# One copy of expert numbers for four groups, and one wait for a half of a row buffer, on GpSimd

**Profiler page.** How to read it: one execution, slowest core, us unless ns; L and a number is a source line. 1 busy time by engine, 2 the same in 40 slices (tenths; PEclk the granted TensorE clock), 3 DMA queues, 4 the chain that set the end, 5 groups by cost and what they waited for, 6 DMA issues and landing times.

```text
span 4701.6 us, 38570 instructions
## 1 busy us (share of the span) xinstructions
PE 3635.2 (77%) x9534; PEld 1681.4 (36%) x9534; DVE 2652.8 (56%) x6318; ACT 1086.7 (23%) x2432; POOL 2665.7 (57%) x2853
## 2 busy tenths in 40 slices
PE   8999997987887878787772896468866776776676
PEld 2444554433343334344341342234322222222222
DVE  1232113004887599997878768698854344444433
ACT  1344322001212254533331111012111111111111
POOL 0000000001887577778887767468777777777776
PEclk9999997998998888888785898689989888888888
DMA  7121221223999899999998888789999999999998
GB/s 265 58 65 51 67 63 29 78 71 142 357 345 324 295 337 327 335 345 339 348 338 286 327 329 313 259 296 353 335 334 357 334 350 336 334 343 345 339 333 299
DMA packets 475435, 1267.39 MB, mean 270 GB/s; under 512 B 56664, under 2 KB 186104, under 8 KB 472992
## 3 DMA queue, kind: packets, MB, share of 16 engines
q0 software_dynamic: 297888, 1084.10, 63.3%
q1 hardware_dynamic: 175680, 176.51, 12.0%
q10 hardware_dynamic: 1728, 5.24, 0.3%
HBM read 1250.85 MB, written 14.84 MB: 269 GB/s over the span
## 4 chain that ended last, share of the span: by engine, by line
POOL 31%; PE 28%; issue 19%; DVE 15%; DMA 4%; ACT 2%; POOLq 1%; SPq 0%; DVEq 0%; ACTq 0%
POOL vrows L700 16%; POOL urows L688 11%; PE bank_pa L781 7%; PE bank_pv L781 7%; DVE vsum L1491 5%; DVE urows L1450 3%; PE bank_xa L781 3%; POOL pad_p L667 2%; PE bank_xv L781 2%; POOL experts_now L681 2%; PE bank_o L803 1%; PE bank_xv L803 1%; DMA vrows<-in_expert_v,experts_now 1%; DMA urows<-in_expert_u,experts_now 1%; PE bank_s L853 1%
## 5 line engine op out<-in xcount | busy, mean ns | idle before, releaser
L1450 DVE CUSTOM_DVE_ANT_0 urows<-urows,h_tile 128x1024 f32<-128x1024 f32 x1024 | 1236.7, 1226 | 809.3 <-DMA urows<-in_expert_u,experts_now 781.3
L700 POOL DMA_INDIRECT vrows<-in_expert_v,experts_now x1024 | 1203.7, 1175 | 273.4 <-issue 238.1
L688 POOL DMA_INDIRECT urows<-in_expert_u,experts_now x1024 | 1112.1, 1086 | 307.1 <-issue 304.3
L781 PE MATMUL bank_pa<-hT,w 128*128 128x512 f32 x1792 | 835.2, 621 | 80.3 <-DMA w<-in_w_heads 39.9
L803 PE MATMUL bank_s<-vrows,vdiag 128*128 128x512 f32 x1024 | 555.5, 705 | 234.4 <-DMA vrows<-in_expert_v,experts_now 212.2
L716 POOL DMA_DIRECT2D h_tile<-h_tiles x2 | 1.3, 652 | 1113.6 <-DMA h_tiles<-region 1113.6
L803 PE MATMUL bank_o<-vrows,vdiag 128*128 128x512 f32 x768 | 450.7, 672 | 198.4 <-DMA vrows<-in_expert_v,experts_now 157.3
L781 PEld LDWEIGHTS bank_pa<-hT,w 128*128 128x128 f32 x1792 | 351.0, 200 | 532.9 <-issue 474.3
L1164 ACT ACTIVATE vdiag<-ident,weights 128x128 f32<-128x128 f32 x640 | 214.1, 392 | 1393.6 <-DVE weights L1468 1212.9
L1491 DVE SCALAR_TENSOR_TENSOR vsum<-vrows,weights,vsum 128x1024 f32<-128x1024 f32 x384 | 493.8, 1286 | 39.1 <-DMA vrows<-in_expert_v,experts_now 28.6
L803 PEld LDWEIGHTS bank_s<-vrows,vdiag 128*128 128x128 f32 x1024 | 226.1, 227 | 563.7 <-issue 450.9
(11 more groups left out here) (264 smaller groups left out, 3784.6 us busy)
## 6 DMA issues: line engine op xcount, KB each, us to landing
w<-in_w_heads SPq DMA_DIRECT2D x120, 512.0 KB, 6.7
w<-in_w_merge SPq DMA_DIRECT2D x48, 512.0 KB, 3.7
w<-in_w_query SPq DMA_DIRECT2D x32, 576.0 KB, 7.3
urows<-in_expert_u,experts_now POOLq DMA_INDIRECT x1024, 6.1
vrows<-in_expert_v,experts_now POOLq DMA_INDIRECT x1024, 6.3
urows<-in_w_ada SPq DMA_DIRECT2D x8, 1536.0 KB, 7.7
vrows<-in_w_ada SPq DMA_DIRECT2D x8, 1536.0 KB, 7.4
w<-in_w_out SPq DMA_DIRECT2D x16, 512.0 KB, 6.0
```

Source lines behind the costliest of these rows:

```text
L688: pool.indirect_dma_start(out=urows[:, h * GS + k, :], out_offset=None, in_=ins["expert_u"], in_offset=bass.IndirectOffsetOnAxis(ap=now[:, ...
L700: pool.indirect_dma_start(out=vrows[:, h * GS + k, :], out_offset=None, in_=ins["expert_v"], in_offset=bass.IndirectOffsetOnAxis(ap=now[:, ...
L781: mm = pe.matmul(out, lhsT(c), rhs(c), start=(c == 0), stop=(c == n - 1))
L1450: dve.tensor_tensor_reduce(urows[:, j, :], urows[:, j, :], h2_tile[:, b, :], 1.0, 0.0, ALU.mult, ALU.add, dots[:, p, k:k + 1]).then_inc(u_ ...
```

**Starting point.**

| what | before |
|---|---|
| median of three runs | 4699.75 us (4692.89 to 4710.6) |
| profiled execution, its own time | 4703.92 us |
| its span | 4701.6 us |
| TensorE busy | 3635.2 us, 77% |
| VectorE busy | 2652.8 us, 56% |
| GpSimd busy | 2665.7 us, 57% |
| V gathers, 1024, mean | 1175 ns |
| U gathers, 1024, mean | 1086 ns |
| fences, 512 by GpSimd, mean | 437 ns |
| bytes through the gather queue | 1084.10 MB of 1267.39 MB |

**Task.**

```python
def chunk(xc):                      # 128 tokens
    ...                             # routing: experts (128 x 8 x 16), softmaxed shares g
    u = jnp.take(expert_u, experts, axis=0)
    vv = jnp.take(expert_v, experts, axis=0)
    a = jax.nn.gelu(jnp.einsum('td,thkd->thk', xc, u), approximate=False) * g
    return jnp.einsum('thk,thkd->td', a, vv)
```

**Change tried.** GpSimd copied the expert numbers of one group (four columns) from `experts` to `now` before each U gather. Now it copies those of four groups (16 columns, a "quad") at once, into one of two sides of a `now` twice as large, and waits for that copy once. The waits for the four rows of a half of `urows` or `vrows` become one, for its last row. The loops on GpSimd go over two quads a turn, so that the side is a constant.

```diff
-        now = sb("experts_now", [P, 4, GS], U32)
+        now = sb("experts_now", [P, 2, 4, GS], U32)
...
-            def gather_u(tile, quad, r):
-
-                n, at, h, turn = 4 * quad + (tile * GPT + r), r % 4, r % 2, 2 * quad + (tile * GPT + r) // 2
-                pool.tensor_copy(now[:, at, :], experts[:, tile % 2, ds(4 * GS * quad + r * GS, GS)])\
-                    .then_inc(now_set, 1)
-                pool.wait_ge(now_set, n + 1)
-                for k in range(h * GS, (h + 1) * GS):
-                    pool.wait_ge(u_read[k], turn)
+            def numbers(tile, quad, side):
+
+                pool.tensor_copy(now[:, side, :, :].rearrange("p r k -> p (r k)"),
+                                 experts[:, tile % 2, ds(4 * GS * quad, 4 * GS)]).then_inc(now_set, 1)
+                pool.wait_ge(now_set, tile * (GPT // 4) + quad + 1)
+
+            def gather_u(tile, quad, r, side):
+
+                h, turn = r % 2, 2 * quad + (tile * GPT + r) // 2
+                pool.wait_ge(u_read[h * GS + GS - 1], turn)
                 fence()
                 for k in range(GS):
                     pool.indirect_dma_start(
                         out=urows[:, h * GS + k, :], out_offset=None, in_=ins["expert_u"],
-                        in_offset=bass.IndirectOffsetOnAxis(ap=now[:, at, k:k + 1], axis=0))\
+                        in_offset=bass.IndirectOffsetOnAxis(ap=now[:, side, r, k:k + 1], axis=0))\
                         .then_inc(u_in[h * GS + k], 16)
 
-            def gather_v(tile, quad, r):
+            def gather_v(tile, quad, r, side):
 
                 h, turn = r % 2, 2 * quad + (tile * GPT + r) // 2
-                for k in range(h * GS, (h + 1) * GS):
-                    pool.wait_ge(v_read[k], turn)
+                pool.wait_ge(v_read[h * GS + GS - 1], turn)
                 fence()
...
+            def first_three(tile, quad, side):
+                for r in range(3):
+                    gather_u(tile, quad, r + 1, side)
+                    gather_v(tile, quad, r, side)
...
-                    gather_u(tile, 0, 4)
-                    gather_v(tile, 0, 3)
-                    with pool.Fori(1, GPT // 4 - 1) as quad:
-                        for r in range(4):
-                            gather_u(tile, quad, r + 1)
-                            gather_v(tile, quad, r)
...
+                    numbers(tile, 1, 1)
+                    gather_u(tile, 1, 0, 1)
+                    gather_v(tile, 0, 3, 0)
+                    with pool.Fori(0, GPT // 8 - 1) as i:
+                        for b in range(2):
+                            quad = 2 * i + (b + 1)
+                            first_three(tile, quad, 1 - b)
+                            numbers(tile, quad + 1, b)
+                            gather_u(tile, quad + 1, 0, b)
+                            gather_v(tile, quad, 3, 1 - b)
```

More of the change, by code:

```diff
@@ L701, in gather_v @@
                         out=vrows[:, h * GS + k, :], out_offset=None, in_=ins["expert_v"],
-                        in_offset=bass.IndirectOffsetOnAxis(ap=now[:, r, k:k + 1], axis=0))\
+                        in_offset=bass.IndirectOffsetOnAxis(ap=now[:, side, r, k:k + 1], axis=0))\
                         .then_inc(v_in[h * GS + k], 16)
+            def first_three(tile, quad, side):
+                for r in range(3):
+                    gather_u(tile, quad, r + 1, side)
+                    gather_v(tile, quad, r, side)
             def own_loads(tile, s):
@@ L717, in _ @@
                 pool.wait_ge(listed, HEADS * s + 1)
[L718 to L721, removed]
+                numbers(tile, 0, 0)
+                gather_u(tile, 0, 0, 0)
+                first_three(tile, 0, 0)
                 pool.wait_ge(listed, HEADS * s + 2)
-                gather_u(tile, 0, 4)
+                numbers(tile, 1, 1)
+                gather_u(tile, 1, 0, 1)
@@ L740, in _ @@
-                gather_v(tile, HEADS - 1, 3)
+                gather_v(tile, 0, 3, 0)
+                with pool.Fori(0, HEADS // 2 - 1) as i:
+                    for b in range(2):
+                        head = 2 * i + (b + 1)
+                        first_three(tile, head, 1 - b)
+                        pool.wait_ge(listed, head + (HEADS * s + 2))
+                        numbers(tile, head + 1, b)
+                        gather_u(tile, head + 1, 0, b)
+                        gather_v(tile, head, 3, 1 - b)
@@ L742, in _ @@
+                gather_u(tile, HEADS - 1, 1, 1)
+                gather_v(tile, HEADS - 1, 0, 1)
+                gather_u(tile, HEADS - 1, 2, 1)
+                gather_v(tile, HEADS - 1, 1, 1)
+                for j in range(2):
+                    pool.wait_ge(record_out[j], 16 * HEADS * (s + 1))
+                tile_loads(tile + 1)
+                gather_u(tile, HEADS - 1, 3, 1)
+                gather_v(tile, HEADS - 1, 2, 1)
+                gather_v(tile, HEADS - 1, 3, 1)
                 for tile in range(NT * s + 1, NT * (s + 1)):
@@ L751, in _ @@
                     own_loads(tile, s)
-                    gather_u(tile, 0, 4)
-                    gather_v(tile, 0, 3)
-                    with pool.Fori(1, GPT // 4 - 1) as quad:
-                        for r in range(4):
-                            gather_u(tile, quad, r + 1)
-                            gather_v(tile, quad, r)
[L758 to L761, removed]
+                    numbers(tile, 1, 1)
+                    gather_u(tile, 1, 0, 1)
+                    gather_v(tile, 0, 3, 0)
+                    with pool.Fori(0, GPT // 8 - 1) as i:
+                        for b in range(2):
+                            quad = 2 * i + (b + 1)
[3 more added lines that the diff above has]
+                            gather_v(tile, quad, 3, 1 - b)
+                    first_three(tile, GPT // 4 - 1, 1)
+                    gather_v(tile, GPT // 4 - 1, 3, 1)
         @block.tensor
```

**Forecast.** The prediction took GpSimd's issue of gathers as the bound, with the DMA engines nearly one. It summed 50 us over the last 96 groups and 40 us over the earlier 160 to 90 us: 4610 us, range 4560 to 4690.

**After the run.** Run time went down by 2.3%.

The changed kernel takes 4590.38 us, median of four runs (4579.79 to 4592.04), beside 4696.32 us of the kernel before in the same session. The ratio is 0.9769, 95% interval 0.9751 to 0.9787: 2.3% faster, about 106 us. The profiled execution has a span of 4589.7 us against 4701.6 us.

A forecast was written before the change was run, and what follows sets the result against it.

The forecast's parts named there:

- GpSimd sets the pace in the last three tiles: Last 96 groups, without attention: GpSimd issues without a pause, 12.1 us a group; VectorE busy 41%, PE 71%.
- Most of the gain from the copies, little from the row waits: Gap ahead of the first U gather: 1.45 us with a copy, 0.35 us without; copy and row waits taken off together.
- 0.75 us of gap a group: Last 96 groups, gap before U gathers: 1.0 us off three of four groups, 72 us if nothing else stops it.
- The discount to 0.5 us: Last 96 groups: DMA engines, busy 0.94, would allow 0.7 us a group; 0.5 us counted instead of 0.75.
- 50 us late, 40 us early: Gain of 0.5 us a group in the last 96 groups, 0.25 us in the earlier 160 beside VectorE's holds and attention.
- The way to the slower side, denser gathers that delay 216 weight loads: Attention's weight loads: 0.5 us more on each costs 108 us, time near 4730 us; slower was given 0.07.

**Why the prediction was right, with one reason that was not.**

The main cause, outright: GpSimd's order of issue sets the pace of the gathers, and for each of 256 groups it made a small copy and waited for it; now it does so 64 times. With that copy made once for four groups, and all four row waits of a half left in, the kernel takes 4592.6 us (ratio to the kernel before 0.9779, interval 0.9751 to 0.9806), as fast as with the whole change (4590.4 us, 0.9769).

**GpSimd sets the pace in the last three tiles: right.** It was read from a stretch in which GpSimd works almost without a pause while VectorE is busy 41% and TensorE 71%. With a quarter of the gathered bytes taken away the kernel before did not get faster (4737 us, 0.9% slower), and the changed one did not either (4603 us, 0.9806 of the time before instead of 0.9769). The Trainium skill, page "Perfetto Trace Analysis", section "DMA Instruction — SWDGE (GPSIMD)", says that the profile's end of a gather is the end of making its descriptors, not that of the movement of data. The traces agree: one gather occupies GpSimd for 1.1 us and lands 6.2 us after its issue.

**Most of the gain from the copies, little from the row waits: right in the sum, the split was left open.** The forecast took both together off the gap. With only the row waits changed the kernel takes 4686.0 us (0.997 of before, interval 0.9958 to 0.9982), about 0.3%; on top of the single copy they are worth 0.1%, not distinguishable from nothing. The gap between U and V gathers, which had four row waits and no copy, was 0.35 us before and is 0.34 us now with one, which fits with waits that are already met being worked off behind the gather under way. They show only behind a wait for a copy, by 0.14 us (the fence starts 0.17 instead of 0.31 us after the copy's end).

**0.75 us of gap a group: right.** Over 90 groups of the last three tiles (the 165th to the 254th of 256), GpSimd's records give for one group: copies 0.48 us before and 0.12 us now, pauses ahead of U gathers 1.31 and 1.13 us, idle time ahead of fences 0.36 and 0.19 us. The sum is 0.71 us.

**The discount to 0.5 us: too large, and wrong in its reason; that 0.5 lies near the measured value is in part luck.** The forecast took a third of the gap away again because the DMA engines were busy 0.94 and would have to fill up. The groups went from 12.39 to 11.78 us, 0.61 us each, so the net discount was 0.10 us and not 0.25. The DMA engines went to 0.97 and 358 GB/s. With halved V gathers, at a DMA share of 0.77 to 0.80, the same change gained 52.5 us over the last three tiles instead of 58.8, so there is no sign that the DMA engines had taken anything back there. What took time back is seen on GpSimd itself: its fences grew from 0.49 to 0.67 us a group, while its gathers took 0.07 us less. So 0.71 less 0.17 and plus 0.07 gives the 0.61 us. Two rows, from 3600 to 4500 us, show the fences; the first is of the kernel before, the second of the changed one:

```profile
L667 POOL TENSOR_TENSOR pad_p<-zeros 1x1 f32<-1x1 f32 x145 | 35.0, 242 | 28.0 <-POOL experts_now L681 13.0 <-DVE dots L1450 11.4
```

```profile
L667 POOL TENSOR_TENSOR pad_p<-zeros 1x1 f32<-1x1 f32 x152 | 51.0, 336 | 15.9 <-DVE dots L1460 10.8 <-POOL experts_now L680 2.6
```

Here the first small operation behind the V gathers still meets VectorE's work and is drawn out; before, this was the copy, now it is the fence. When unneeded copies were put in again, waited for only a group later, the fences fell back to 228 ns. What draws them out can be read from the traces: a long fence lasts until VectorE's operation has ended. In the changed kernel the fence of 0.51 us at 3515.46 ends 0.05 us after this row of VectorE:

```profile
3514.70 1.22 DVE L1460 CUSTOM_DVE_ANT_0 urows<-urows,h_tile 128x1024 f32<-128x1024 f32 x1
```

So it is throughout. In the kernel before, 201 of the 512 fences last over 0.23 us, and each of them ends 0.04 to 0.05 us after the end of a VectorE operation that ran when it started; the other 311 take 0.18 us at the mean. Of the 2048 gathers 541 occupy GpSimd for over 1.1 us, and each of those ends 0.81 to 0.88 us after the end of such an operation. The Trainium skill, page "SBUF — State Buffer", section "Who interferes with whom", says that a VectorE instruction with two SBUF inputs contends with a GpSimd instruction that reads SBUF. The traces agree: under 168 of the 201 long fences VectorE was multiplying U rows or summing V rows, both with two inputs in SBUF; the other 33 fell under other VectorE operations. No run here took VectorE's operation away. Such a fence of 1.24 us in the kernel before, under a sum of V rows:

```profile
2015.64 1.24 POOL L667 TENSOR_TENSOR pad_p<-zeros 1x1 f32<-1x1 f32 x1
2017.04 1.98 POOL L688 DMA_INDIRECT urows<-in_expert_u,experts_now  x1 [0.15 <-DVE vsum L1491]
```

**What a removed copy was worth, split.** With 192 unneeded copies put back and waited for late, the kernel takes 4630.5 us (0.9847); with each waited for at once, 4677.4 us (0.997). So of the 2.0% that copy and wait cost together, from 0.9769 to 0.997, the copy's work is 0.8% and the wait right behind it 1.2%: by these ratios about 37 and 58 us, 0.2 and 0.3 us for each of 192. Each of the two shares is known to about 0.3%, so that the wait costs more than the work is likely but not shown. The loops over two quads, which stayed in both, bring nothing that can be measured: with them and the waited copies the ratio is 0.997, and so it is with the old loops and single row waits.

**50 us late, 40 us early: nearly right, both too small.** Measured between stores of finished tiles, the last three tiles gained 58.8 us, 0.61 us for each of 96 groups, and everything before 53.0 us, 0.33 us for each of 160. Beside the attention GpSimd turned part of the saving into waiting for VectorE's reads, 119.7 us before and 150.1 us after over nearly the same stretch, as forecast; the waits for TensorE's reads of V rows grew too, from 1.1 to 14.9 us.

**The way to the slower side, denser gathers that delay 216 weight loads: did not come.** The largest group of loads, 120 for the attention heads, lands after 7.5 us at the median instead of 6.7, yet the matmuls of that group wait less for them, 26.5 us instead of 39.9. The 4730 us named for this way is not the sum of its own terms: 108 us on top of 4610 give 4718. The forecast of 4610 us lies 20 us above the measured 4590 us, and its range of 4560 to 4690 us holds it.

**What to carry to other kernels.**

On an engine that only issues, look at the gap ahead of each batch: a copy that the engine must itself wait for cost 0.8% of the time here by its work and 1.2% by the wait behind it, so prepare the indices of several batches at once, or a batch ahead. Waits that are already met when they are reached, behind an instruction still under way, are hardly worth removing. A long VectorE operation can hold up the small operations and the gathers of GpSimd, so look at whether a GpSimd record ends with one of VectorE's. A DMA share of 0.94 is no proof that the DMA engines set the pace; moving fewer bytes with the same number of gathers tests it.

**What the runs showed of the hardware that was not expected.**

- Fewer bytes made the kernel before slower: with V gathers of 2 KB a row instead of 4 KB it took 4737.2 us against 4691.5 us, 0.9% more. Its fences on GpSimd took 286.4 us in sum instead of 223.6 us, and V gathers 1203 ns each instead of 1175. The rows landed earlier and VectorE's work shifted onto GpSimd's fences: in 90 groups of the last three tiles VectorE was at a long operation during 77 of the 88 fences behind U gathers, against 17 of 88 with whole gathers. This fits the longer fences, but was not tested by itself.
- GpSimd lost more time to VectorE than to the removed copies. If every fence of the kernel before had taken 0.183 us and every gather 0.954 us, their means where VectorE did nothing, GpSimd would have been busy 490 us less (an estimate from 223.6 us of fences and 2315.7 us of gathers). How much of that would shorten the kernel no run shows.
- A copy of 16 columns takes GpSimd hardly longer than one of 4: 535 ns at the mean against 503 ns in the last three tiles. Both are mostly time under VectorE's operations; where none ran, over the whole kernel, it was 210 against 198 ns.
- A copy that keeps GpSimd busy for about 0.5 us by the profile costs the kernel 0.2 us when nothing waits for it. The Trainium skill, page "Perfetto Trace Analysis", section "GPSIMD Engine Instruction", advises to time such instructions by the spacing of their starts and not by the reported span. The trace agrees: copies recorded with 0.95 and 0.20 us were followed by the start of the fence after 0.92 and 0.15 us, so the records overrun the next start.
